# Weight staging in four half-size buffers, with transfers on two queues and casts on three engines

### What does this kernel compute?

```python
def mixer_layer(x, conv_buf, shift_prev, wkv0, ...):
    xn = rms_norm(x, norm_g)
    p = xn @ w_in
    pc, pr = p[..., :CONV_COLS], p[..., CONV_COLS:]
    ...
    u = cg * h
    ...
    y_conv = bg * z * jax.nn.silu(gc)
    ...
    pr = pr + mu_shift * (pr_prev - pr)
    ...
    o, s_fin = wkv7_scan(rf, wf, kf, vf, kk, af, wkv0.astype(f32))
    ...
    y_rwkv = (on + bonus.reshape(bsz, T, RWKV_W)).astype(x.dtype) * jax.nn.silu(gr)
    y = jnp.concatenate([y_conv, y_rwkv], axis=-1) @ w_out
    return x + y, new_conv, new_shift, s_fin.astype(wkv0.dtype)
```

### Which lines change?

A staged block becomes 128 columns wide (512 KB, packets of 512 B) instead of 256, and the same stretch of PMW holds four such buffers instead of two. The transfers of even blocks are issued by SyncE, those of odd blocks by ScalarE. The casts go round GpSimd, ScalarE and VectorE. There are 33 blocks of w_in and 8 of w_out, in place of 17 (the last of them 128 wide) and 4.

```diff
@@ -322,31 +322,28 @@
     for hp in range(4):
         P.op("pool", lambda h, hp=hp: h.memset(SVb[hp][0][0:64, :], 0.0), r=[], w=["SV%d_0s" % hp])
 
-    WCH = 256
-    stg = [PMW[:, 0:8 * WCH], PMW[:, 8 * WCH:16 * WCH]]
-    nblk_w = (INC + WCH - 1) // WCH
+    WCH = 128
+    NSTG = 4
+    stg = [PMW[:, i * 8 * WCH:(i + 1) * 8 * WCH] for i in range(NSTG)]
+    cast_eng = ["pool", "act", "dve"]
     wi = 0
-    for b in range(nblk_w):
+    for b in range(INC // WCH):
         c0 = b * WCH
-        cw_ = min(WCH, INC - c0)
-        s = stg[wi % 2]
-        sv = s.rearrange("p (k c) -> p k c", k=8)[:, :, 0:cw_]
-        dma("sp", sv, win_d[:, c0:c0 + cw_].rearrange("(k p) c -> p k c", p=128), [], ["stg%d" % (wi % 2)],
-            "stg%d" % (wi % 2))
-        eng = "pool" if b % 2 == 0 else "act"
-        wkeys = ["Wb%d" % g for g in range(c0 // 128, (c0 + cw_ + 127) // 128)]
-        cp(eng, Wb[:, :, c0:c0 + cw_], sv, ["stg%d" % (wi % 2)], wkeys)
+        s = stg[wi % NSTG]
+        sv = s.rearrange("p (k c) -> p k c", k=8)
+        dma("sp" if wi % 2 == 0 else "act", sv, win_d[:, c0:c0 + WCH].rearrange("(k p) c -> p k c", p=128), [],
+            ["stg%d" % (wi % NSTG)], "stg%d" % (wi % NSTG))
+        cp(cast_eng[wi % 3], Wb[:, :, c0:c0 + WCH], sv, ["stg%d" % (wi % NSTG)], ["Wb%d" % (c0 // 128)])
         wi += 1
     for b in range(D // WCH):
         c0 = b * WCH
-        s = stg[wi % 2]
+        s = stg[wi % NSTG]
         sv = s.rearrange("p (k c) -> p k c", k=8)
-        dma("sp", sv, wout_d[:, c0:c0 + WCH].rearrange("(k p) c -> p k c", p=128), [], ["stg%d" % (wi % 2)],
-            "stg%d" % (wi % 2))
-        eng = "pool" if b % 2 == 0 else "act"
-        cp(eng, Wo[:, :, c0:c0 + WCH], sv, ["stg%d" % (wi % 2)], ["Wo"])
+        dma("sp" if wi % 2 == 0 else "act", sv, wout_d[:, c0:c0 + WCH].rearrange("(k p) c -> p k c", p=128), [],
+            ["stg%d" % (wi % NSTG)], "stg%d" % (wi % NSTG))
+        cp(cast_eng[wi % 3], Wo[:, :, c0:c0 + WCH], sv, ["stg%d" % (wi % NSTG)], ["Wo"])
         wi += 1
-    STGK = ["stg0", "stg1"]
+    STGK = ["stg%d" % i for i in range(NSTG)]
 
     xt_i = [0]
```

### Where does the old version spend its time?

The page is one execution under the profiler, slowest core; times in us unless marked ns, Lnnn a source line. Parts: engine busy times, 40 slices in busy tenths (PEclk is TensorE's granted clock), DMA queues, the critical chain, the costliest instruction groups (busy, mean ns, idle before and its releaser), DMA issues.

```text
span 2439.6 us, 41773 instructions; the slowest of 8 cores (2427.5 to 2439.6 us)
## 1 busy us (share of the span) xinstructions
PE 1250.2 (51%) x13184; PEld 878.9 (36%) x13184; DVE 1157.7 (47%) x2290; ACT 851.9 (35%) x2010; POOL 387.7 (16%) x695
## 2 busy tenths in 40 slices
PE   0158666766767676676667756766764420000002
PEld 0146544544544454444445434544543310000001
DVE  0045435533553454455345435534542214898894
ACT  1245435534543553454345335435522420000000
POOL 1131011102101110211111021012101101222221
PEclk9985677576667657866866677577556555555555
DMA  8600010000001000100100010000001001000001
GB/s 227 199 1 2 2 52 1 2 18 35 2 2 52 2 2 1 53 2 1 53 1 2 1 44 2 10 27 1 3 11 39 14 24 25 14 3 17 17 0 35
DMA packets 40923, 61.03 MB, mean 25 GB/s; under 512 B 10019, under 2 KB 32547, under 8 KB 40582
## 3 DMA queue, kind: packets, MB, share of 16 engines
q1 hardware_dynamic: 36294, 56.67, 7.2%
q10 hardware_dynamic: 4416, 1.71, 0.3%
HBM read 45.25 MB, written 13.12 MB: 24 GB/s over the span
## 4 chain that ended last, share of the span: by engine, by line
PE 35%; DVE 27%; issue 12%; DMA 10%; ACT 10%; POOL 5%; DVEq 1%; ACTq 0%; SPq 0%; POOLq 0%
PE ps L266 35%; DVE sb_SCR L279 10%; ACT L276 3%; DMA sb_PMW<-w_in 3%; ACT sb_SCR L276 2%; DVE sb_SCR L652 2%; POOL sb_SCR L279 2%; DMA sb_SCR<-scr 2%; DVE sb_SCR L863 2%; ACT sb_xnb L276 2%; DVE sb_SCR L870 1%; DVE sb_SCR L294 1%; DVE sb_SCR L488 1%; DMA scr<-sb_tmS 1%; DVE sb_PMW L288 1%
## 5 line engine op out<-in xcount | busy, mean ns | idle before, releaser
L266 PE MATMUL ps<-sb_SCR 64*64 64x64 bf16 (+3 forms) x6400 | 469.8, 257 | 80.3 <-DVE sb_SCR L294 72.8
L279 POOL TENSOR_TENSOR sb_SCR<-sb_SCR 128x256 f32<-128x256 f32 (+3 forms) x240 | 234.0, 975 | 1316.3 <-DVE sb_SCR L279 333.9
L266 PEld LDWEIGHTS ps<-sb_SCR 64*64 64x64 bf16 (+2 forms) x6400 | 375.1, 149 | 133.4 <-issue 115.4
L266 PE MATMUL ps<-sb_xnT,sb_Wb 128*128 128x256 bf16 (+1 forms) x2376 | 355.6, 317 | 129.9 <-DVE sb_hbuf L279 40.4
L276 ACT ACT_TABLE_LOAD x206 | 264.3, 1283 | 257.0 <-DVE sb_SCR L495 94.1
L279 DVE TENSOR_TENSOR sb_SCR<-sb_SCR 128x1024 f32<-128x1024 f32 (+3 forms) x296 | 280.6, 957 | 146.9 <-DMA sb_SCR<-scr 56.2
L266 PEld LDWEIGHTS ps<-sb_xnT,sb_Wb 128*128 128x128 bf16 x2376 | 255.5, 116 | 224.6 <-issue 162.2
L266 PE MATMUL ps<-sb_SCR,sb_identb 64*64 64x128 bf16 (+1 forms) x2304 | 289.4, 258 | 91.3 <-DVE sb_SCR L294 57.7
L266 PEld LDWEIGHTS ps<-sb_SCR,sb_identb 64*64 64x64 bf16 x2304 | 168.2, 126 | 164.9 <-issue 134.6
L292 ACT COPY sb_O<-ps 128x64 f32<-128x64 f32 (+1 forms) x132 | 28.3, 214 | 544.2 <-PE ps L266 519.3
L266 PE MATMUL ps<-sb_cst,sb_tmS 128*128 128x128 f32 x8 | 2.4, 454 | 416.0 <-DMA sb_tmS<-scr 415.9
(11 more groups left out here) (94 smaller groups left out, 1488.3 us busy)
## 6 DMA issues: line engine op xcount, KB each, us to landing
sb_PMW<-w_in SPq DMA_DIRECT2D x16, 1024.0 KB, 6.4
sb_xt<-x SPq DMA_DIRECT2D x17, 512.0 KB, 5.1
sb_hbuf<-x SPq DMA_DIRECT2D x17, 512.0 KB, 3.4
y<-sb_hbuf SPq DMA_DIRECT2D x17, 512.0 KB, 2.7
sb_PMW<-w_out SPq DMA_DIRECT2D x4, 1024.0 KB, 8.0
sb_SCR<-swkv SPq DMA_DIRECT2D x4, 512.0 KB, 3.8
wkv_s<-sb_SCR SPq DMA_DIRECT2D x4, 512.0 KB, 2.6
sb_gb<-gb SPq DMA_DIRECT2D x1, 1024.0 KB, 7.5
```

The lines of the kernel that those rows point to most:

```text
L266: P.op("pe", lambda h: h.matmul(out, lhsT, rhs, start=start, stop=stop), r=r, w=w)
L279: P.op(eng, lambda h: h.tensor_tensor(out, a, b, op), r=r, w=w)
```

### How fast was the old version?

| | before |
|---|---|
| median of 3 runs | 2448.22 us (2443.91 to 2449.48) |
| the profiled execution: time | 2441.49 us |
| its span, slowest core (all 8: 2427.5 to 2439.6) | 2439.6 us |
| busy, share of the span | PE 51%, DVE 47%, ACT 35%, POOL 16% |
| w_in transfers of 1024 KB, issue to landing | 6.4 us median, x16 |
| w_out transfers of 1024 KB, issue to landing | 8.0 us median, x4 |

### What happened to the run time?

The edit hardly moved the run time (+0.3%).

| | before | after |
|---|---|---|
| median of 35 runs each | 2444.05 us | 2450.75 us |
| lowest to highest | 2435.24 to 2451.51 | 2446.39 to 2456.67 |
| span of the profiled execution, slowest core | 2439.6 us | 2450.2 us |
| last cast of w_in ends, mean of 8 cores | 81.6 us | 85.3 us |
| first norm begins on ScalarE, mean of 8 cores | 100.6 us (96.6 to 104.1) | 108.7 us (105.5 to 112.2) |

The ratio is 1.003, with a 95% interval of 1.0023 to 1.0037: 0.3% slower, about 7 us. The loading stage takes 8.1 us longer, and the rest as long as before: from the first norm to the end a core ran for 2332.2 us before and 2333.0 us after (mean of 8 cores; on the slowest core 2336 us, 2439.6 less 103.55, and 2340 us, 2450.2 less 109.95). Of the 8.1 us, 3.7 are lost up to the last cast of w_in and 4.4 between it and the first norm, where only w_out and x are loaded.

A forecast was written before the change was run, and what follows sets the result against it. The prediction took weight loading to be bound by the turn of a staging buffer: 6.7 instead of 8.4 us per 2.1 MB over 10.25 groups, 17 us less, minus a third, leaves 12 us: 2436 us, range 2426 to 2446.

The forecast's parts named there:

- What the stage sheds the end gets: Weight loading, until 102.9 us: the first norm stands behind ScalarE's last cast, so time saved there shortens the whole kernel equally.
- The stage is limited by the turn of a buffer: Weight loading: buffer turn, not DMA engines, sets 8.42 us per 2.1 MB; one block moves in 2.7 us at 384 GB/s.
- A 512 B packet takes 26.3 ns: Weight loading: price taken from the last w_in block, 439 packets over 1.4 us; four blocks then need 6.7 us of engines.
- A third off: Weight loading: cut from the 17 us gain for buffers waiting behind ScalarE's casts and 26 ns perhaps not holding; leaves 12 us.
- The way to slower that was named: Weight loading: 512 B packets cost 43 ns, 41,984 take 113 us of engines instead of 71.5, about 2465 us; slower 0.08.

### Why was the prediction wrong?

**Outcome and main cause.** The forecast was 2436 us, 12 us faster than the three runs known then; measured were 2450.75 against 2444.05 us, a ratio of 1.003 (1.0023 to 1.0037), so slower. The slowdown came from order. The change put every odd weight transfer into ScalarE's list, behind ScalarE's casts, while all w_out casts, now on three engines, still wrote one dependency key (the name by which the scheduler orders operations) and so ran one behind another. In the w_out part the DMA engines of the slowest core then stood empty once for some 3.5 us and once for some 1.5 us, although a buffer was free, and the first norm waited for the last cast. With a key for each w_out cast, and nothing else altered, the loss was gone: 2441.4 us, 0.9995 of the kernel before (0.9985 to 1.0006). With SyncE issuing all transfers and the one key kept it was gone as well: 1.0004 (0.9995 to 1.0014). So neither the key nor ScalarE's transfers did the harm alone; together they did. Of the 8.1 us that the first norm came later, 3.7 had been lost by the last cast of w_in, where every cast has its own key; with SyncE issuing all transfers that cast came as early as before within 1 us (80.7 against 81.6 us), and with both queues and 1 KB packets too (81.6 us). With a key for each w_out cast it stayed 2.5 us late, but from there to the norm 15.5 us passed, in place of 19.0 before the change and 23.3 after it, which made up for it.

**"What the stage sheds the end gets": right.** By this step a shorter loading stage makes the whole kernel shorter by as much. The first norm began 8.1 us later (108.7 against 100.6 us, mean of 8 cores) and the time rose by about 7. With one queue and packets of 1 KB or 4 KB it began 10.5 and 12.4 us earlier, and by their ratios (0.9964 and 0.9947) the time fell by about 9 and 13 us.

**"The stage is limited by the turn of a buffer": right, and worth 10.5 us.** By this step the load of the kernel before waits for a staging buffer to come free, and not for the DMA engines. Four half-size buffers and casts on three engines, with 1 KB packets and one queue, brought the first norm to 90.1 us and the kernel to 0.9964 (0.9946 to 0.9981); the DMA engines went from 86% to 94% busy between 20 and 80 us, and from 249 to 280 GB/s. What of this the third casting engine gave was not tried by itself.

**"A 512 B packet takes 26.3 ns": the first mis-sized term.** At that price a group of four blocks needs 6.7 us of the engines, against a period of 8.42 us before. It came from 1.4 us at the end of w_in, when one block alone was in flight. With four buffers kept full through one queue a packet took 31.3 ns, so the group (4,096 packets on 16 engines) needs 8.0 us, and three quarters of the gain are gone; measured, the stage with one queue was 1.6 us shorter than before the change (98.9 against 100.6 us). At 512 B and one queue the stage was 8.8 us longer than at 1 KB (98.9 against 90.1 us). The kernel before hardly noticed the same packets (0.9997, 0.9988 to 1.0006): its engines had idle time to pay with. The Trainium skill, "DMA: Bandwidth & Descriptors", section "Specifications", gives 512 B as the smallest transfer that still runs at line rate. These runs differ: 248 GB/s at 512 B and 280 at 1 KB, with the engines 94 to 96% busy in both.

**"A third off" for ScalarE's order: the second mis-sized term.** From its 17 us the forecast took off some 5 for free buffers waiting behind ScalarE's casts and for dearer packets together. ScalarE's queue with the chained casts cost 9.7 us of the stage with 512 B packets (108.7 against 98.9 us) and 12.3 with 1 KB (102.4 against 90.1). The forecast saw that a free buffer can wait behind a cast on ScalarE, but took no account of the key that chains the w_out casts: in the kernel before no engine that casts had transfers to issue. The second queue brought nothing to set against it. The section "Issuing engines are not separate DMA queues" of the Trainium skill's page "DMA: Bandwidth & Descriptors" says that transfers from several engines interleave on the same 16 DMA engines, and that only issue time is saved. The trace agrees: the two queues had 45.1% and 44.9% of the engines, and together 238 GB/s in the mean of 8 cores, against 248 through one.

**The sum.** The 8.1 us by which the first norm came later divide into -10.5 for deeper staging, +8.8 for 512 B packets and +9.7 for ScalarE's queue with the chained casts. Each step is the difference of two runs that follow each other, so they add up to the whole by themselves, and the sum proves nothing; in another order packets cost 6.3 us and the queue 12.3. How a key for each w_out cast would do with one queue, or with 1 KB packets, was not tried. One loading stage differs by a microsecond or so from run to run: the w_in part, alike in two of the kernels, ended at 85.3 and 84.1 us.

**The way to slower that was named** (43 ns a packet, 2465 us) had the direction but not the cause: a packet took 30 to 31 ns, and with 512 B packets alone the kernel before kept its time (0.9997), as the kernel with four buffers and one queue did (1.0004).

### What carries over to other kernels?

Price a packet in a stretch in which the engines are as full as the change will make them; a short tail flatters it. Before a transfer is moved to a computing engine, list what stands ahead of it in that engine's order, and see that casts of separate columns don't share one dependency key. When a stage gets more buffers, keep the long packets: a block can be halved by rows instead of columns.

### What was not expected of the hardware?

With one queue, four buffers and 4 KB packets the 16 DMA engines were 95.5% busy from 20 to 80 us and moved 286 GB/s a core (mean of 8 cores, all loading at once), while single 1.5 us slices reached 388; going from 1 KB to 4 KB packets was worth only 6 GB/s, and a packet took 54 ns per KB in both. The Trainium skill, "DMA: Bandwidth & Descriptors", section "Specifications", gives about 358 GB/s as what HBM hands to one core; no run here shows that over the stage, and single slices went above it. A busy share near 100% was thus no sign that the engines moved bytes at their best rate: at 96% busy they moved 248 GB/s with 512 B packets, and at 86% the kernel before moved 249.
